# Value and down projections of a ConvFFN as plain fp32 on unsplit weights, with no weight splitting on GpSimd

## The edit

Merge and gate blocks keep the split in two fp32r parts, now with the low part on VectorE throughout. Value and down blocks aren't split: TensorE reads the raw fp32 block as it was loaded, with a plain fp32 right side of 128 tokens (value) or plain fp32 `f` (down). The split of `f` and the adding of the two halves of the value product go away, and GpSimd only clears two buffers in this stage. The raw blocks have 7 buffers in place of 5, the parts 4, and the down job comes one tile behind the gate instead of two.

```diff
@@ -1779,8 +1779,9 @@
     with ExitStack() as ctx:
         sb = lambda n, s, d=F32: ctx.enter_context(nc.sbuf_tensor(n, s, d))
         sem = sh.sem
-        SLOTS_W, AHEAD = 5, 3
-        w = WeightSlots(nc, sh, ctx, "m", SLOTS_W, SLOTS_W)
+        RAW, SPLIT, AHEAD = 7, 4, 3
...
         img = sb("m_img", [P, 2, ROWS_OWN, W2])
         cacc = sb("m_cacc", [P, 2, 2, ROWS_OUT, GRID_W])
         ge = sb("m_ge", [P, 2, OUT])
-        f2 = sb("m_f2", [P, 2, 2, OUT])
         f = sb("m_f", [P, 2, OUT])
-        f_hi, f_lo = sb("m_f_hi", [P, 2, OUT], F32R), sb("m_f_lo", [P, 2, OUT], F32R)
 
         rows_in = lambda tile, i: tile[:, 4 * i:4 * i + 4].rearrange("p k n -> p (k n)")
...
-        gate_ok, tap, ge_ok, f2_ok, f_ok, f_hi_ok, f_lo_ok = (
-            sem(f"m_{x}") for x in ("gate_ok", "tap", "ge_ok", "f2_ok", "f_ok", "f_hi_ok", "f_lo_ok"))
+        gate_ok, tap, ge_ok, f_ok = (sem(f"m_{x}") for x in ("gate_ok", "tap", "ge_ok", "f_ok"))
+        loaded = [sem(f"m_loaded{i}") for i in range(RAW)]
+        w_hi_ok, w_lo_ok = sem("m_w_hi_ok"), sem("m_w_lo_ok")
         fss_ok, fln_ok, frs_ok, res_ok = (sem(f"m_{x}") for x in ("fss_ok", "fln_ok", "frs_ok", "res_ok"))
...
-        DOWN_LAG = 2
         JOBS = [("dn", k) for k in range(KT)] + [("lru", k) for k in range(KT)] + [("out", k) for k in range(KT)]
-        for t in range(FF_TILES + DOWN_LAG):
-            if t < FF_TILES:
-                JOBS.append(("gate", t))
-            if t >= DOWN_LAG:
-                JOBS.append(("down", t - DOWN_LAG))
-            if t < FF_TILES:
-                JOBS.append(("val", t))
+        for t in range(FF_TILES):
+            JOBS.append(("gate", t))
+            if t and t < FF_TILES - 1:
+                JOBS.append(("down", t - 1))
+            JOBS.append(("val", t))
+        JOBS += [("down", FF_TILES - 2), ("down", FF_TILES - 1)]
         MERGE = 3 * KT
         RESIDUAL_AT = (4, 5)
         TAPS = 10
+        job_no = {job: n for n, job in enumerate(JOBS)}
+        SPLITS = [n for n, (kind, _) in enumerate(JOBS) if kind not in ("val", "down")]
+        split_no = {n: s for s, n in enumerate(SPLITS)}
...
-        def by_vector(n):
-            kind, i = JOBS[n]
-            return n % 2 == 0 if n < MERGE else kind == "gate"
-
-        def high(e, n):
-            slot, no = n % SLOTS_W, n // SLOTS_W
-            e.wait_ge(w.loaded[slot], 16 * no + 16)
-
-            wait(e, mm_ok, n - SLOTS_W + 1)
-            e.activation(w.hi[:, slot], w.raw[:, slot], ACT.Copy).then_inc(w.hi_ok[slot], 1)
-
-        def low(e, n):
-            slot, no = n % SLOTS_W, n // SLOTS_W
-            e.wait_ge(w.hi_ok[slot], no + 1)
-            e.tensor_tensor(w.lo[:, slot], w.raw[:, slot], w.hi[:, slot].bitcast(F32), ALU.subtract).then_inc(w.lo_ok[slot], 1)
+        def weights_loaded(e, n):
+            e.wait_ge(loaded[n % RAW], 16 * (n // RAW) + 16)
+
+        def high(e, s):
+
+            n = SPLITS[s]
+            weights_loaded(e, n)
+            if s >= SPLIT:
+                e.wait_ge(mm_ok, SPLITS[s - SPLIT] + 1)
+            e.activation(w_hi[:, s % SPLIT], raw[:, n % RAW], ACT.Copy).then_inc(w_hi_ok, 1)
+
+        def low(e, s):
+            e.wait_ge(w_hi_ok, s + 1)
+            e.tensor_tensor(w_lo[:, s % SPLIT], raw[:, SPLITS[s] % RAW], w_hi[:, s % SPLIT].bitcast(F32), ALU.subtract).then_inc(w_lo_ok, 1)
 
         @block.sync
         def _(e):
             for n, (kind, i) in enumerate(JOBS):
-                slot = n % SLOTS_W
-                wait(e, w.lo_ok[slot], n // SLOTS_W)
-                e.dma_start(w.raw[:, slot], source(kind, i)).then_inc(w.loaded[slot], 16)
+                before = n - RAW
+                if before in split_no:
+                    e.wait_ge(w_lo_ok, split_no[before] + 1)
+                elif before >= 0:
+                    e.wait_ge(mm_ok, before + 1)
+                e.dma_start(raw[:, n % RAW], source(kind, i)).then_inc(loaded[n % RAW], 16)
...
         def _(e):
             e.memset(wide[:], 0.0).then_inc(zero, 1)
             e.memset(img[:], 0.0).then_inc(zero, 1)
-            for n in range(len(JOBS)):
-                if not by_vector(n):
-                    low(e, n)
...
-            def up_job(n):
-                kind, t = JOBS[n]
-                slot = n % SLOTS_W
-                e.wait_ge(w.lo_ok[slot], n // SLOTS_W + 1)
-                if kind == "gate":
-                    if t < 2:
-
-                        e.wait_ge(gain_ok, t + 1)
-                    wait(e, gate_ok, t - 1)
-                    for k in range(KT):
-                        if t == 0:
-                            e.wait_ge(v_ok, k + 1)
-                        for m, (wt, part_of_v) in enumerate(((w.hi, v_hi), (w.lo, v_hi), (w.hi, v_lo))):
-                            mm = e.matmul(ps_g[t % 2][:, 0:OWN], wt[:, slot, k], part_of_v[:, k], start=(k == 0 and m == 0),
-                                          stop=(k == KT - 1 and m == 2))
-                else:
-
-                    wait(e, f2_ok, t - 2)
-                    for k in range(KT):
-                        for m, wt in enumerate((w.hi, w.lo)):
-                            mm = e.matmul(ps_v[t % 3][:, 0:2 * OUT].rearrange("p (s n) -> p s n", s=2), wt[:, slot, k],
-                                          v[:, :, k, GRID_W:GRID_W + OUT], start=(k == 0 and m == 0), stop=(k == KT - 1 and m == 1))
+            def gate_job(n, t):
+                slot = split_no[n] % SPLIT
+                e.wait_ge(w_lo_ok, split_no[n] + 1)
+                if t < 2:
+
+                    e.wait_ge(gain_ok, t + 1)
+                wait(e, gate_ok, t - 1)
+                for k in range(KT):
+                    if t == 0:
+                        e.wait_ge(v_ok, k + 1)
+                    for m, (wt, part_of_v) in enumerate(((w_hi, v_hi), (w_lo, v_hi), (w_hi, v_lo))):
+                        mm = e.matmul(ps_g[t % 2][:, 0:OWN], wt[:, slot, k], part_of_v[:, k], start=(k == 0 and m == 0),
+                                      stop=(k == KT - 1 and m == 2))
                 mm.then_inc(mm_ok, 1)
 
-            def down_job(n):
-
-                t = JOBS[n][1]
-                slot = n % SLOTS_W
-                e.wait_ge(w.lo_ok[slot], n // SLOTS_W + 1)
-                e.wait_ge(f_lo_ok, t + 1)
-                rows = lambda x, half: x[:, slot].rearrange("p k n -> p (k n)")[:, half * 512:half * 512 + 512]
-                for m, (fp, wp) in enumerate(((f_hi, w.hi), (f_hi, w.lo), (f_lo, w.hi))):
-                    for half in range(2):
-                        mm = e.matmul(ps_d[half][:], fp[:, t % 2], rows(wp, half), start=(t == 0 and m == 0),
-                                      stop=(t == FF_TILES - 1 and m == 2))
+            def val_job(n, t):
+                weights_loaded(e, n)
+
+                wait(e, f_ok, t - 2)
+                for k in range(KT):
+                    mm = e.matmul(ps_v[t % 3][:, 0:OUT], raw[:, n % RAW, k], hw[:, k, GRID_W:GRID_W + OUT], start=(k == 0), stop=(k == KT - 1))
+                mm.then_inc(mm_ok, 1)
+
+            def down_job(n, t):
+                weights_loaded(e, n)
+                e.wait_ge(f_ok, t + 1)
+                rows = raw[:, n % RAW].rearrange("p k n -> p (k n)")
+                for half in range(2):
+                    mm = e.matmul(ps_d[half][:], f[:, t % 2], rows[:, half * 512:half * 512 + 512], start=(t == 0), stop=(t == FF_TILES - 1))
                 mm.then_inc(mm_ok, 1)
 
             for n in range(MERGE, len(JOBS)):
                 kind, t = JOBS[n]
-                if kind == "down":
-                    down_job(n)
-                else:
-                    up_job(n)
+                {"gate": gate_job, "val": val_job, "down": down_job}[kind](n, t)
...
             for k in range(KT):
-                if k == KT // 2 and by_vector(0):
+                if k == KT // 2:
                     low(e, 0)
                 split_low(k, yd_lo[:, k], sh.y_dn[:, k], yd_hi[:, k], yd_hi_ok, yd_ok)
             for n in range(1, AHEAD):
-                if by_vector(n):
-                    low(e, n)
+                low(e, n)
             for n in range(MERGE):
-                if by_vector(n + AHEAD):
+                if n + AHEAD < MERGE + 2:
                     low(e, n + AHEAD)
                 if n < KT:
                     split_low(n, yl_lo[:, n], yl[:, n], yl_hi[:, n], yl_hi_ok, yl_ok)
...
                 b = t % 2
                 e.wait_ge(ge_ok, t + 1)
                 e.wait_ge(mm_ok, job_no["val", t] + 1)
-                wait(e, f_ok, t - 1)
-                e.tensor_tensor(f2[:, b], ge[:, b].unsqueeze(1).broadcast_to([P, 2, OUT]),
-                                ps_v[t % 3][:, 0:2 * OUT].rearrange("p (s n) -> p s n", s=2), ALU.mult).then_inc(f2_ok, 1)
-                e.wait_ge(f2_ok, t + 1)
-
-                wait(e, f_lo_ok, t - 1)
-                e.tensor_tensor(f[:, b], f2[:, b, 0], f2[:, b, 1], ALU.add).then_inc(f_ok, 1)
-
                 if t >= 2:
```

(73 more changed lines are left out.)

## What the kernel has to compute

```python
...
    mix = (g_dn * (y_dn @ w_branch_dn[l]) + g_lru * (y_lru @ w_branch_lru[l])) @ w_out[l]
    h = h + gate_rows(rmsnorm(mix, g_post_mix[l]), m_c[2], m_x[2], n_cur)
    u = modulate(rmsnorm(h, g_pre_ffn[l]), m_c[3], m_c[4], m_x[3], m_x[4], n_cur)
    f_gate, f_val = jnp.split(u @ w_up[l], 2, axis=-1)
    f_gate = ffn_dwconv(f_gate, ffn_dw[l], n_cur, rows) + ffn_dw_b[l]
    f = jax.nn.gelu(f_gate) * f_val
    h = h + gate_rows(rmsnorm(f @ w_down[l], g_post_ffn[l]), m_c[5], m_x[5], n_cur)
```

## Baseline

| stretch, us | what runs | TensorE busy | VectorE busy | GpSimd busy | granted clock | DMA busy share, GB/s |
|---|---|---|---|---|---|---|
| whole span | | 74% | 62% | 45% | 0.863 | 84 GB/s |
| 100 to 140 | input projection, waits for weights | 31.36 of 40 | 21.10 | 0.00 | 0.84 | 0.76, 246 |
| 300 to 340 | projection | 37.67 of 40 | 17.00 | 15.01 | 0.99 | 0.22, 75 |
| 1820 to 1860 | merge | 36.27 of 40 | 16.93 | 14.35 | 1.00 | 0.50, 162 |
| 1940 to 2180 | feed-forward, mean of 6 stretches of 40 | 30.6 of 40 | 35.6 | 19.1 | 0.84 | 0.48, 156 |

### Profiler output for the unedited kernel

One profiled execution on the slowest core, in us unless ns is written; L12 is line 12 of the kernel. 1 busy time (PEld: TensorE's weight loads), 2 busy tenths in 40 slices (PEclk: granted clock), 3 DMA queues, 4 the chain that ended last, 5 costly groups with the idle time before them and its releaser, 6 DMA issues. The chain is left out here.

```text
span 2219.8 us, 27216 instructions; the slowest of 8 cores (2204.8 to 2219.8 us)
## 1 busy us (share of the span) xinstructions
PE 1646.9 (74%) x10350; PEld 1453.5 (65%) x10350; DVE 1380.7 (62%) x2001; ACT 899.2 (41%) x1501; POOL 996.5 (45%) x613
## 2 busy tenths in 40 slices
PE   7787777777859666665178888888888687787776
PEld 3447666666748555553067887887887586676765
DVE  1542445555428888888435665666656474988886
ACT  3311333333334444444335555554555236333333
POOL 0106444444337666662145655555555132444443
PEclk9888888888969888887569999999999698888887
DMA  8733212221132111100213003012000262444452
GB/s 254 221 117 105 78 63 76 73 79 60 41 116 81 54 56 49 48 29 8 74 74 97 14 13 96 15 31 78 13 15 1 81 209 90 152 153 161 152 162 67
DMA packets 68192, 186.03 MB, mean 84 GB/s; under 512 B 10544, under 2 KB 33200, under 8 KB 64864
## 3 DMA queue, kind: packets, MB, share of 16 engines
q1 hardware_dynamic: 57696, 158.05, 22.6%
q10 hardware_dynamic: 10368, 26.25, 3.2%
HBM read 162.69 MB, written 21.58 MB: 83 GB/s over the span
## 5 line engine op out<-in xcount | busy, mean ns | idle before, releaser
L1306 POOL TENSOR_TENSOR d_am<-d_at,d_level 128x512 fp32r<-128x512 f32 (+1 forms) x224 | 257.7, 1166 | 313.5 <-PE d_ps_x L1398 180.4
L1871 POOL TENSOR_TENSOR m_w_lo<-m_raw,m_w_hi 128x1024 fp32r<-128x1024 f32 x76 | 185.1, 2451 | 253.2 <-ACT m_w_hi L1866 253.1
L1552 DVE TENSOR_TENSOR d_tt<-d_tt,d_ps_x 128x512 fp32r<-128x512 f32 (+1 forms) x192 | 123.6, 650 | 175.7 <-PE d_ps_x L1407 174.4
L619 PE MATMUL p_ps_d<-u_hi,p_w_hi 128*128 128x396 f32 (+3 forms) x640 | 200.4, 313 | 11.3 <-POOL p_w_lo L518 11.3
L619 PE MATMUL p_ps_d<-u_hi,p_w_lo 128*128 128x396 f32 (+3 forms) x640 | 197.6, 309 | 0.0
L619 PE MATMUL p_ps_d<-u_lo,p_w_hi 128*128 128x396 f32 (+3 forms) x640 | 196.5, 307 | 0.0
L1714 ACT ACTIVATE d_ut<-d_ps_u 128x512 fp32r<-128x512 f32 (+1 forms) x192 | 107.4, 571 | 184.2 <-PE d_ps_u L1412 177.4
L921 PE MATMUL l_ps_g<-l_xc,l_wg 128*128 128x512 f32 (+1 forms) x192 | 87.8, 617 | 124.9 <-ACT l_r L1056 124.9
L1709 ACT ACTIVATE d_xs<-d_ps_x 128x512 fp32r<-128x512 f32 (+1 forms) x224 | 124.8, 573 | 119.1 <-PE d_ps_x L1398 98.4
L909 PE MATMUL l_ps_d<-u_hi,l_w_hi 128*128 128x256 f32 (+3 forms) x448 | 138.4, 309 | 22.0 <-POOL l_w_lo L518 15.9
L1407 PE MATMUL d_ps_x<-d_xs,d_ut 128*128 128x256 f32 x720 | 126.0, 301 | 37.8 <-ACT d_xs L1709 37.0
(11 more groups left out here) (330 smaller groups left out, 4928.9 us busy)
## 6 DMA issues: line engine op xcount, KB each, us to landing
m_raw<-in_w_up SPq DMA_DIRECT2D x64, 512.0 KB, 3.5
p_raw<-in_w_in SPq DMA_DIRECT2D x32, 512.0 KB, 3.6
l_raw<-in_w_in SPq DMA_DIRECT2D x32, 512.0 KB, 3.6
m_raw<-in_w_down SPq DMA_DIRECT2D x32, 512.0 KB, 3.5
a_ada_w<-in_w_ada SPq DMA_DIRECT2D x14, 1024.0 KB, 8.0
m_raw<-in_w_merge SPq DMA_DIRECT2D x24, 512.0 KB, 4.4
g_ada_w<-in_w_ada SPq DMA_DIRECT2D x10, 1024.0 KB, 9.1
d_rbt<-decay_scratch SPq DMA_DIRECT2D x60, 128.0 KB, 4.0
```

The lines of the kernel that those rows point to most:

```text
L619: mm = e.matmul(ps_d[no % 3][:, 0:width], wt[:, slot, k, :], u[:, k, c0:c0 + width], start=(i == 0), stop=(i == 3 * KT - 1))
L1306: e.tensor_tensor(by_two(am[half][:, l % 2], n), by_two(at[half], n), spread(level_mask[:, s:s + n // 2, l, :]), ALU.mult).then_inc(am_ok[ ...
L1552: e.tensor_tensor(tt[half][:, 0:n], tt[half][:, 0:n].bitcast(F32), of4(ps_x[half])[:, 0:n], ALU.add).then_inc(tt_ok[half], 1)
L1871: e.tensor_tensor(w.lo[:, slot], w.raw[:, slot], w.hi[:, slot].bitcast(F32), ALU.subtract).then_inc(w.lo_ok[slot], 1)
```

## On the chip

New time over old: 0.9459, so faster.

The changed kernel takes 2101.84 us (median, lowest 2099.08), 0.9459 of the kernel before, with a 95% interval of 0.9436 to 0.9482. That is 120 us less. Single disturbed executions, in which the cores of a die ran at a lower clock (up to 2187.67 us), are left out of the ratio.

A forecast was written before the change was run, and what follows sets the result against it. VectorE, held up by GpSimd, was taken to bound the feed-forward stage before, and TensorE after. 2219 us less 109 (32 tiles x 3.4) plus 2 for the merge gave 2112 us, range 2088 to 2148.

The forecast's parts named there:

- VectorE, not TensorE, bound the stage before: Feed-forward stage of the kernel before: VectorE sets the pace at 10.1 us a tile, with hardly a gap.
- 4.3 us a tile put on the hold-ups: Feed-forward taps: each of GpSimd's two subtractions holds VectorE up by about 2.15 us, 4.3 us a tile.
- VectorE is left with 4.5 us a tile: Changed feed-forward tile: convolution items 0.34 + 0.28 + 1.91 + 0.29, gate low part 1.22, product 0.3, near 4.5 us.
- TensorE binds at 6.35 us, gate 2.9, down 1.7, value 1.75: Changed feed-forward tile: TensorE's three jobs take 6.35 us at full clock and set the pace.
- The clock goes to 0.99 or 1.00: Feed-forward stage: with TensorE nearly always busy, the clock should be near 0.99 to 1.00.
- The strongest way to a slower kernel: Feed-forward stage: DMA starvation halves the clock, 12.7 us a tile, 83 us more, 2302 us; chance of slower 0.03.
- The down job's f is ready 1.5 us before its turn: Changed feed-forward tile: f, the down job's input, is ready 1.5 us before TensorE reaches that job.
- The weights slow a tile to 6.6 to 6.8 us: Feed-forward stage: weights need 247 GB/s, what the input projection got while waiting, so a tile takes 6.6 to 6.8 us.
- The sum: Whole kernel: 2219 us, less 109 us in the feed-forward stage (32 x 3.4), plus 2, gives 2112 us.
- The merge loses 0 to 3 us: Merge: all 24 low parts go to VectorE, mostly off the path, against fewer hold-ups; 0 to 3 us lost.

## Review

### Why the prediction was right

The prediction was 2112 us with a range of 2088 to 2148; the kernel measured 2101.84 us, from 2221.92. The main cause of the 120 us: GpSimd's two weight subtractions a tile held VectorE, which set the pace of the feed-forward stage, for about 4.2 us of each 10.0 us tile. Handing two such subtractions back to GpSimd on unused data took the changed kernel from 2101.84 to 2174.48 us. Moving the subtractions of the kernel before to VectorE, which gave the busiest engine more to do, made it faster, from 2218.23 to 2155.14 us. The remaining 53 us come with the rest of the change. With the subtractions on VectorE, its items and 1 us of waits for ScalarE filled 8.1 us a tile; the changed kernel leaves it 4.35 us of items, and TensorE takes over at 6.4. The largest item that went is the low parts of value and down (2.35 us a tile), which plain fp32 doesn't need. With the split of f put back into the changed kernel a tile took 6.63 us, against 8.07 us with the subtractions on VectorE, so most of the rest doesn't come from f; but the new order of the jobs and the changed buffers were not tried apart from plain fp32, and how the three share it stays open.

Point by point:

- **VectorE, not TensorE, bound the stage before: right.** VectorE was busy 35.6 of 40 us, TensorE 30.6. The 4.3 us a tile put on the hold-ups measured 4.2. The clue was one and the same item with two lengths: the run of seven taps took 4.07 us where it overlapped GpSimd and 1.91 us where it didn't, and the second tap took 2.43 and 0.28 us. After the change all of them show the short time (medians 0.346 us and 0.281 us for the two first taps, 1.92 us for the seven). The Trainium skill, page "SBUF — State Buffer", section "Who interferes with whom", says that VectorE and GpSimd share a port pair as an exclusive lock: when the VectorE instruction has two inputs in SBUF, or is one such as `tensor_scalar` in a mode that uses both ports, whichever comes second waits for the other's whole instruction. The traces agree: with the subtractions back on unused data, a tap that starts 0.55 us into a subtraction of 2.65 us ends at 2007.30, just behind the subtraction at 2007.22. No run here shows the mode by itself.
- **VectorE is left with 4.5 us a tile: right.** The items measure 0.35, 0.28, 1.92, 0.29, 1.23 and 0.28 us, 4.35 us (the prediction's own terms add up to 4.34, which it rounded up), and VectorE waited 46.7 us in 25 tiles for the gate image, 1.9 us a tile.
- **TensorE binds at 6.35 us, gate 2.9, down 1.7, value 1.75: right.** It measured 2.87, 1.72 and 1.78, 6.37 us. The key was to price a plain fp32 product from another stage of the same trace, where four products of 128 columns took 1.11 us in all, about 0.22 us each as they overlap. The Trainium skill, page "FP8 and Floating Point Precision", section "TensorE Precision Notes", gives true fp32 four passes through the array. The trace is near that in its ratio: 128 plain columns take 0.22 us and 256 fp32r columns 0.12 us, 3.7 times as much a column. Value costs about the same as before (1.9 us as two passes over 256 columns) and down 0.3 us more, so nothing of the gain is TensorE's own; with half of the down product left out the tile lost 0.65 of the 0.86 us spared, which shows that TensorE binds now.
- **The clock goes to 0.99 or 1.00: right.** It was 1.00 in all four stretches of 40 us, against 0.84 before. The kernel before with its subtractions on VectorE also had 1.00 in three of four stretches, with TensorE busy 31.6 of 40 us. The strongest way to a slower kernel, late weights that drop the clock to half, did not occur.
- **The down job's f is ready 1.5 us before its turn: about right on average, 1.3 us measured, but uneven.** Over 25 tiles the margin ran from 0.5 to 2.3 us. The step left out is that loads at the higher rate land later: 4.8 us after their issue for gate and value blocks where it was 3.5 us before. ScalarE waited up to 2.7 us for raw gate weights, and VectorE's low part, which stands ahead of the product, waited up to 1.1 us for ScalarE in 15 of the 25 tiles. With 0.5 us left even in the tightest tile it cost nothing. Putting the split of f back, with its wait for ScalarE, used up part of the margin and cost 0.2 us a tile; TensorE waited for it in 3 tiles of 24.
- **The weights slow a tile to 6.6 to 6.8 us: wrong, the mis-sized term.** The pace was 6.46 us on the slowest core. The prediction took the 246 GB/s of an earlier stage, which waited for weights, as a ceiling; the changed kernel moved up to 252 GB/s with TensorE busy 40.00 of 40 us, and with half of the down product left out it moved 272 to 278 GB/s in three of four stretches (231 in the fourth). What a stage that waits was given is not what the DMA can give: that stage's own buffers may have been the limit (not tried). The sum used about 6.7 us and so was 0.24 us a tile too slow; as it also put the pace before at 10.1 us where it was 10.0, the saving came out only 0.14 us a tile too small (3.54 us measured, 3.4 predicted), some 4 us in 31 tiles.
- **The merge loses 0 to 3 us: wrong in sign, small.** The first tap came 3.5 us earlier on the slowest core. Its place varies by some 20 us between the cores of one run, so one profile doesn't settle it, but the mean of the eight cores was 1878.0 us before and 1871 to 1874 us in all five profiled kernels in which VectorE does every subtraction of the merge.
- **The end was left out.** From the last first tap to the last instruction it fell from 24.2 to 15.9 us, 8.3 us where the sum had one tile of 3.4 us. The last convolution too had been held up, and behind it stood two down jobs of six matmuls each (2203.9 to 2209.3, 5.4 us at a granted clock of 0.50), where now one of four follows the last f (1.96 us at 1.00).

In the two profiled executions the last three points make 4, 5.5 and 5 us, which is why 121.5 us were saved where the sum had 107. The sum started from 2219 us and the kernel before later had a median of 2221.92, so the measured median lies 10 us below the prediction. That the tile's saving came so near is in part luck, since both its paces, before and after, were put too long.

### What to carry to other kernels

Look for one instruction of one shape with two durations in the trace, and at what GpSimd does in the longer ones: if the busy time of the engine that sets the pace is partly waiting, work taken from GpSimd can be worth more than work taken from that engine, and even moving it onto that engine can pay (2.35 us of subtractions bought back 4.2 us of hold-ups). Then price the engine that binds next, job by job, from rows of the same trace, and stop there: TensorE's 6.37 us decided the result, and the further 1.9 us a tile that VectorE then had to spare were worth nothing. A rate that another stage reached while waiting is no ceiling for the weights.

### What the runs showed of the hardware

A GpSimd subtraction of 128x1024 fp32 holds up a VectorE instruction of 128x128 that reads one tensor just as it holds up one that reads two. With both subtractions placed under the two first taps, whose other operands are one number per partition, these took 2.33 and 2.39 us in place of 0.35 and 0.28 (medians of 32 tiles), and the seven two-input taps behind them kept their 1.92 us; in the kernel before, where the second subtraction fell on the seven, they took 4.07 us. What VectorE loses is what is left of the subtraction's length. The other way round, one subtraction that GpSimd began 0.44 us before the end of VectorE's two-input low part took 2.65 us, against a median of 2.36 us; this was read in one place only.
